# A hybrid backbone layer on eight cores: another order of loads, norms, keys and queries ahead of the attention

## Chip, cores and metric

The kernel runs on the 8 cores of one Trainium2 chip, one batch element per core. The time is the device time of the slowest core in microseconds.

## What is computed

One trunk layer: 2048 latent tokens of width 1024 per core, and 256 context tokens. Cut to what matters:

```
hx = x * (1 + scale_x) + shift_x            # x: (2048, 1024), from silu(c) @ w_ada + b_ada
hc = ctx * (1 + scale_c) + shift_c          # ctx: (256, 1024)
xc, bc, cc, gc, cq, ckv, kr, gm, g_conv, g_mla = split(hx @ w_in)
q  = rms_norm(cq, 256) @ w_uq               # 8 heads, 64 plain + 32 rotary columns
kn, v = rms_norm(ckv, 128) @ w_ukv          # 8 heads of 64 and 64, for latent and context tokens
att = softmax((qn @ kn.T + rope(qr) @ rope(kr).T) * 96 ** -0.5) @ v   # 2304 keys, no rope on context
y_conv = (silu(gc) * bc * conv3(cc * xc)) @ w_out_conv
y_mla  = (silu(gm) * att) @ w_out_mla
y = (sigmoid(g_conv) * y_conv + sigmoid(g_mla) * y_mla) @ w_o
out = layer_norm(2 ** 0.25 * x + gate_x * y)
```

## The kernel before

The program is written engine by engine, every order by hand, with semaphores. It has four parts; the change touches the first (`sync_0` ... `vector_0`) and the start and fills of the second (`tensor_1`, `vector_1`).

Part 0 works in five chunks `ci` of keys: chunk 0 is the context (256 tokens), chunks 1 to 4 are 512 latent tokens each. In the text x(n, hf) is half hf (4 of 8 slabs of 128 channels, 1 MB) of latent tokens n, so chunk ci reads x(ci-1, 0) and x(ci-1, 1). SP issues all loads in one queue: modulation weights `wa`, a stream of 512 KB weight pieces through three buffers `wst` (w0 to w5 of the input projection, u0 for keys and values, u1 and u2 for queries), context and x through buffers `xst` (`x_dma`, L390 to L399), rotary tables `tabk` and `tabq`, and later the copies of rotary keys into `kT` (`krot_dma`, L404). VectorE modulates the context (L717) and half of x(0) (L724), POOL the rest of x (`modulate`, L459 to L463) and adds the rotary terms (L471). TensorE's `compressed(ci, what)` (L606) makes one product of 8 matmuls each: what 0 is ckv, 1 the rotary key, 2 and 3 the halves of cq. `px_bank` puts it in one of banks 0 to 3. `sum_keys` and `sum_queries` (L632, L638) sum squares that ScalarE made (L506); ScalarE takes logarithm and Exp (L516, L519), VectorE multiplies (`norm_keys` L732, `norm_queries` L737). From the normed ckv come `keys` (L648) and `values` (L655), from the normed cq `queries` (L665); they go through banks 4 to 7 in a ring in the order of the list `UPS`. ScalarE copies even keys (L525) and values (L530), VectorE odd keys (L743), rotary terms (L752, L754) and queries (L762). Only queries of the first 512 tokens are made here, heads 0 to 3 inside chunk 2 and 4 to 7 behind the values of chunk 2.

Part 1 is the attention: 8 groups of four heads by 512 queries, 18 key chunks of 128 each, so 144 slots k. In a slot TensorE makes two score tiles (`scores`, L866), ScalarE two exponentials of 128 x 1024 (L825), TensorE the sums and products with the values (L884). Between the two score tiles of a slot TensorE makes a piece of other work, a fill: the list `FILL_ORDER` cuts the rest of the products (cq, xc, cc, bc), the keys and values of chunk 4, and the late queries into passes of 4 narrow matmuls, two passes per slot, three where the list says `:3`. One bank, `fill_ps`, holds the fill that runs; VectorE empties it (`fill_out`).

Parts 2 and 3 (L1074 on) make the rest of the projections, the gates, the output and the norm.

What comes just before the attention is written so in `tensor_1` and at the end of ScalarE's part 0:

```python
        scores(0)
        scores(1)
        pe.wait_ge(s_vt, 14)
        for k in range(NK):
```

Of the kernel before, what the change touches and what calls it, by code (L numbers as in the profile page):

```python
# [27 lines left out]
cc01:3 xc02 q14 cc02 q15 q16 q17 xc03 cc03 cq30 q20 q21 cq31 q22 q23 bc00 sq30 q24 bc01 q25 xc10 q26 q27 cc10 xc11:3 q30 q31 cc11:3 q32 q33 xc12:3  # L28
# [3 lines left out]
_k = 0  # L32
for _u in FILL_ORDER:
    _name, _, _slots = _u.partition(":")
    _what = _name[:-2]
    _each = 3 if _slots else 2
    for _c in range(0, PASSES[_what], _each):
        FILL_PARTS[_k] = (len(FILLS), _c, min(_c + _each, PASSES[_what]))
        _k += 1
    FILL_END[_k - 1] = len(FILLS)  # L40
    FILLS.append((_what, int(_name[-2]), int(_name[-1])))
# [7 lines left out]
SQUARE_AT = {3: ("cq", 2, 0), 20: ("cq", 2, 1), 59: ("cq", 3, 0), 65: ("cq", 3, 1)}  # L49
NORM_AT = {32: 2, 78: 3}  # L50
CONV_AT = {55: ((0, 0), (0, 1)), 61: ((0, 2),), 117: ((1, 0), (1, 1)), 121: ((1, 2),)}
# [18 lines left out]
for _p in range(1, 5):  # L70
    if _p in (2, 3):
        UPS.append(("sq", _p - 1, 0))
    if _p == 4:
        UPS += [("q", 1, h) for h in range(4, 8)]
    UPS += [("k", _p - 1, c) for c in range(4)]
    if _p < 4:
        UPS.append(("sk", _p, 0))
    if _p == 4:
        UPS.append(("sk", 4, 0))
# [18 lines left out]
KB = 1024  # L98


def build_program():
# [38 lines left out]
    s_xst = [sem("landed_xst%d" % i) for i in range(3)]  # L140
# [17 lines left out]
    s_vt = sem("values_by_act")  # L158
    s_t12 = sem("rotary_terms_by_dve")
# [76 lines left out]
    def stream_free_count(u):  # L236

        what, k = STREAM[u]
        if what in ("g", "b"):
            return s_gacc, k + 1 if what == "g" else 9  # L240
        by_act = [w == "u" or w == "w" and w_by_act(i) for w, i in STREAM[:u + 1] if w not in ("g", "b")]
        return (s_wca, sum(by_act)) if by_act[-1] else (s_wcp, len(by_act) - sum(by_act))
# [72 lines left out]
    xst = [sb("xst%d" % i, (149 + 8 * i) * KB, [128, 4, 512], F32) for i in range(3)]  # L315
# [24 lines left out]
    def x_use(n, hf):  # L340
        return 1 + 2 * n + hf
# [21 lines left out]
    def px_bank(ci, what):  # L363
        return bank(what if ci == 4 else (what + 2) % 4)
# [15 lines left out]
    def sync_0():  # L380
# [9 lines left out]
        def x_dma(n, hf):  # L390
            u = x_use(n, hf)
            if u == 3:
                sp.wait_ge(s_hxd, 8)
            elif u in (4, 5):
                sp.wait_ge(*hx_counts(1, 4 * (u - 4) + 2))
                sp.wait_ge(*hx_counts(1, 4 * (u - 4) + 3))
            elif u >= 6:
                sp.wait_ge(*hx_counts(1 + (u - 4) // 2, 4 * ((u - 4) % 2) + 3))
            sp.dma_start(out=xst[u % 3][:], in_=xT_d[n, :, 4 * hf:4 * hf + 4, :]).then_inc(s_xst[u % 3], 16)  # L399
# [41 lines left out]
    def gpsimd_0():  # L441
# [36 lines left out]
        for n in range(1, 4):  # L478
            for kc in range(8):
                modulate(n, kc)  # L480
            rotary(n)
        rotary(4)

    def scalar_0():
# [42 lines left out]
        def values(ci):  # L527
            for kt in range(KCH[ci][2], KCH[ci][2] + KCH[ci][3]):
# [22 lines left out]
        scale_up(1)  # L551
# [3 lines left out]
        scale_up(2)  # L555
# [15 lines left out]
    def tensor_0():  # L571
# [13 lines left out]
        def compressed(ci, what, between=None):  # L585
# [72 lines left out]
        def queries(ci, heads):  # L658
            pe.wait_ge(*u_cast_count(2))
# [19 lines left out]
        for ci in range(2, 4):  # L679
# [21 lines left out]
    def vector_0():  # L701
# [139 lines left out]
    def tensor_1():  # L841
# [105 lines left out]
    def vector_1():  # L947
# [84 lines left out]

        for k in range(NK):
# [487 lines left out]
```

## Time and profile before

| | us |
|---|---|
| median of 3 runs | 712.1 (711.72 to 712.21) |
| the profiled execution | 711.48 |
| its span, first to last instruction, slowest core (core 5) | 710.4 |
| spans of the eight cores | 706.6 to 710.4 |
| TensorE busy in the span | 665.5 |
| ScalarE busy | 417.8 |
| VectorE busy | 341.2 |
| POOL busy | 153.8 |

Times below are of core 5 and from the start of the span, where no other core is named. PE is TensorE's matmuls, PEld its weight loads, DVE VectorE, ACT ScalarE, POOL GpSimd, SP SyncE. L and a number is a line of the kernel before. A row of a timeline merges neighbouring instructions of one line: start, us from the first to the end of the last, and how many.

### The profile page before, as it was taken

Reading aid. Unit: us, or ns where it says so; the run is one execution under the profiler, and the core shown is the slowest. Engines: PE = TensorE matmul, PEld = TensorE weight load, DVE = VectorE, ACT = ScalarE, POOL = GpSimd, SP = SyncE. Lnnn points to the kernel's source line nnn. Section 1 sums busy time; section 2 is a strip of 40 time slices with the busy share of each in tenths; the row PEclk is TensorE's granted clock in tenths of the full one; section 3 lists DMA queues with packets and bytes.
Section 4 is the critical chain, followed back from the end, with each engine's and each line's share of the span. In section 5 each row is a group of like instructions: output and inputs, shape, how many; then the busy total and the mean of one; then the engine's idle time right before and its main releaser. Section 6 shows DMA issues by size and latency. Waiting matters only on the chain.

```text
span 710.4 us, 17522 instructions; the slowest of 8 cores (706.6 to 710.4 us)
## 1 busy us (share of the span) xinstructions
PE 665.5 (94%) x6879; PEld 309.8 (44%) x6879; DVE 341.2 (48%) x443; ACT 417.8 (59%) x502; POOL 153.8 (22%) x120
## 2 busy tenths in 40 slices
PE   2559889999999999999999999999999999999994
PEld 0023334545455545555544444444444444444442
DVE  0035723536346423325334655545345755665568
ACT  1037689999999999999997224433221232232125
POOL 1026520000002000000101443408202232233236
PEclk9999999999999999999999999999999999999998
DMA  8999950232202100000200676825601212222123
GB/s 232 338 327 317 263 126 2 62 91 66 70 5 66 58 2 3 3 3 2 91 3 31 188 232 219 253 86 143 183 2 60 89 60 89 69 80 89 60 90 148
DMA packets 21297, 76.40 MB, mean 108 GB/s; under 512 B 2401, under 2 KB 4961, under 8 KB 19042
## 3 DMA queue, kind: packets, MB, share of 16 engines
q1 hardware_dynamic: 21218, 75.28, 33.8%
q8 instruction: 58, 0.95, 0.5%
q14 instruction: 21, 0.17, 0.1%
HBM read 64.52 MB, written 8.39 MB: 103 GB/s over the span
## 4 chain that ended last, share of the span: by engine, by line
PE 84%; ACT 6%; DMA 4%; SPq 2%; issue 2%; DVE 1%; ACTq 0%; DVEq 0%
PE pb L866 16%; PE pb L1317 16%; PE pb L1074 14%; PE pb L884 12%; PE pb L1350 8%; PE pb L1326 8%; PE pb L923 5%; DMA xst<-x_t 4%; ACT pt L825 4%; PE pb L606 3%; PE pb L919 1%; PE pb L916 1%; SPq L383 1%; SPq L295 1%; PE pb L665 1%
## 5 line engine op out<-in xcount | busy, mean ns | idle before, releaser
L825 ACT ACTIVATE pt<-pb 128x1024 bf16<-128x1024 f32 x288 | 281.0, 1022 | 7.8 <-PE pb L866 3.9
L866 PE MATMUL pb<-qT,kT 128*32 128x512 bf16 x2304 | 181.6, 381 | 3.9 <-ACT pt L825 2.1
L1317 PE MATMUL pb<-hxT,wgt 128*128 128x512 bf16 x512 | 115.6, 379 | 0.0
L1074 PE MATMUL pb<-hxT,wbf 128*128 128x512 bf16 x448 | 96.9, 379 | 0.0
L884 PE MATMUL pb<-pt,vals 128*32 128x512 bf16 x1152 | 91.5, 380 | 0.0
L866 PEld LDWEIGHTS pb<-qT,kT 128*32 128x32 bf16 x2304 | 57.0, 95 | 75.9 <-issue 68.9
L1278 ACT ACTIVATE sgc<-pb 128x512 f32<-128x512 f32 x32 | 19.1, 597 | 104.4 <-PE pb L1317 99.8
L1317 PEld LDWEIGHTS pb<-hxT,wgt 128*128 128x128 bf16 x512 | 50.1, 98 | 60.4
L306 POOL CAST wbf<-wst 128x1024 bf16<-128x1024 f32 x11 | 11.6, 1081 | 276.4 <-PE pb L923 145.5
L1074 PEld LDWEIGHTS pb<-hxT,wbf 128*128 128x128 bf16 x448 | 43.8, 98 | 53.0 <-issue 0.4
L923 PE MATMUL pb<-hxT,wbf 128*32 128x512 bf16 x768 | 59.6, 379 | 0.0
L884 PE MATMUL pb<-pt,ones_bf 128*32 128x512 bf16 x576 | 59.3, 381 | 0.0
L1350 PE MATMUL pb<-wo_bf,merged 128*128 128x512 bf16 x256 | 57.2, 379 | 0.0
L1395 DVE TENSOR_TENSOR sgc<-pb,sgc 128x512 f32<-128x512 f32 x32 | 22.1, 691 | 55.3 <-PE pb L1326 52.4
L884 PEld LDWEIGHTS pb<-pt,vals 128*32 128x32 bf16 x1152 | 36.2, 97 | 28.1 <-issue 3.4
L304 ACT CAST wbf<-wst 128x1024 bf16<-128x1024 f32 x13 | 13.6, 1043 | 56.5 <-DMA wst<-w_blk 33.8
L1256 POOL TENSOR_TENSOR mv<-mv,consts 128x1 f32<-128x1 f32 x12 | 17.5, 1456 | 127.3 <-DVE mv L1425 127.3
L1278 ACT ACTIVATE sgl<-pb 128x512 f32<-128x512 f32 x32 | 19.1, 597 | 35.6 <-PE pb L1317 35.6
L1127 ACT ACTIVATE sgm<-pb 128x512 f32<-128x512 f32 x32 | 19.1, 597 | 32.9 <-PE pb L1074 30.7
L1350 PEld LDWEIGHTS pb<-wo_bf,merged 128*128 128x128 bf16 x256 | 25.0, 98 | 30.2
L1258 POOL TENSOR_TENSOR rr<-rr,lnb 128x1024 f32<-128x1024 f32 x12 | 32.7, 2727 | 17.3 <-ACT rr L1266 17.3
L576 PE MATMUL pb<-wa,cs 128*32 128x512 f32 x64 | 15.5, 1057 | 18.8 <-DMA wa<-w_ada 18.8
(141 smaller groups left out, 728.6 us busy)
## 6 DMA issues: line engine op xcount, KB each, us to landing
wst<-w_blk SPq DMA_DIRECT2D x40, 512.0 KB, 5.3
wa<-w_ada SPq DMA_DIRECT2D x8, 1024.0 KB, 17.2
xst<-x_t SPq DMA_DIRECT2D x8, 1024.0 KB, 13.0
out<-rr SPq DMA_DIRECT2D x15, 512.0 KB, 2.7
wst<-x SPq DMA_DIRECT2D x12, 512.0 KB, 3.8
wst<-w_ada SPq DMA_DIRECT2D x8, 512.0 KB, 4.3
wst<-w_o SPq DMA_DIRECT2D x8, 512.0 KB, 4.6
kT<-krot SPq DMA_DIRECT2D x8, 256.0 KB, 8.2
```

What stands on the lines that cost most here:

```text
L606: ins = pe.matmul(px_bank(ci, what)[:, :W], lhsT=wbf[what][:, kc * 128:(kc + 1) * 128], rhs=rhs, start=(kc == 0), stop=(kc == 7))
L825: act.activation(out=pt[i % 4][:], in_=Sps[(i + 1) % 2][:], func=AF.Exp, scale=SM_SCALE).then_inc(s_exp, 1)
L866: ins = pe.matmul(Sps[(i + 1) % 2][m:m + 32, j * 512:(j + 1) * 512], lhsT=kT[:, h0 + j, kt * 128 + m:kt * 128 + m + 32], rhs=qT[:, qc % 2, ...
L884: ins = pe.matmul(out[32 * h:32 * h + 32, :], lhsT=lhsT, rhs=pt[(2 * k + h // 2) % 4][:, (h % 2) * 512:(h % 2 + 1) * 512], start=(kt == 0) ...
L923: ins = pe.matmul(fill_ps[m:m + 32, :], lhsT=w[:, c * 128 + m:c * 128 + m + 32], rhs=hxT[:, c, b * 512:(b + 1) * 512], start=(c == 0), sto ...
L1074: ins = pe.matmul(out, lhsT=wbf[k % 5][:, kc * 128:(kc + 1) * 128], rhs=hxT[:, kc, n * 512:(n + 1) * 512], start=(kc == 0), stop=(kc == 7))
L1258: pool.tensor_tensor(out=rr[s][:], in0=rr[s][:], in1=lnb[:], op=ALU.add).then_inc(s_yp, 1)
L1278: act.activation(out=dst[m % 2][:], in_=gbank(m, t), func=AF.Sigmoid).then_inc(s_sig, 1)
L1317: ins = pe.matmul(gbank(m, t), lhsT=wgt[:, 2 * i + t, kc * 128:(kc + 1) * 128], rhs=hxT[:, kc, n * 512:(n + 1) * 512], start=(kc == 0), st ...
L1326: ins = pe.matmul(gbank(m, t), lhsT=wb[:, j, i * 128:(i + 1) * 128], rhs=src[:, j, n * 512:(n + 1) * 512], start=(j == 0), stop=(j == 3))
L1350: ins = pe.matmul(wbank(m, hf), lhsT=merged[n % 2][:, kc, (m % 4) * 128:(m % 4 + 1) * 128], rhs=wo_bf[:, kc, hf * 512:(hf + 1) * 512], sta ...
L1395: dve.tensor_tensor(out=gate[s][:], in0=gbank(m, t), in1=gate[s][:], op=ALU.mult).then_inc(s_mrg, 1)
```

## The change

- There are five buffers for x; the two new ones lie on the last modulation weights and where queries will be, so x(1,0) waits for the end of the modulation's products. The order on SP is x(1,0), x(1,1), tabk, u1, x(2,0), x(2,1), tabk, u2, tabq, x(3,0), x(3,1).
- The products of the context go to banks 0 and 1, those of chunk 1 to 2, 3, 0, 1. TensorE makes the context's keys ahead of chunk 1's first product. VectorE does the copy of the context's rotary key and its norm between the modulations of the two halves of x(0). ScalarE copies the context's even keys before it casts w2.
- The eight heads of queries stand together behind the values of chunk 2. ScalarE no longer scales u2; POOL does, after the rotary sum of chunk 2.
- Of the last four early values ScalarE copies two, VectorE two behind its last norm.
- The first fill (cq20, eight passes) is taken out of the slots: four passes stand before scores(1), four behind it. The other fills start at slot 1, and no slot has three passes.

The diff, cut to its core:

```diff
-cc01:3 xc02 q14 cc02 q15 q16 q17 xc03 cc03 cq30 q20 q21 cq31 q22 q23 bc00 sq30 q24 bc01 q25 xc10 q26 q27 cc10 xc11:3 q30 q31 cc11:3 q32 q33 xc12:3
+cc01 xc02 q14 cc02 q15 q16 q17 xc03 cc03 cq30 q20 q21 cq31 q22 q23 bc00 sq30 q24 bc01 q25 xc10 q26 q27 cc10 xc11 q30 q31 cc11 q32 q33 xc12
...
-SQUARE_AT = {3: ("cq", 2, 0), 20: ("cq", 2, 1), 59: ("cq", 3, 0), 65: ("cq", 3, 1)}
-NORM_AT = {32: 2, 78: 3}
+SQUARE_AT = {3: ("cq", 2, 0), 18: ("cq", 2, 1), 58: ("cq", 3, 0), 64: ("cq", 3, 1)}
+NORM_AT = {29: 2, 76: 3}
...
-        UPS += [("q", 1, h) for h in range(4, 8)]
+        UPS += [("q", 1, h) for h in range(8)]
...
-    if _p == 2:
-        UPS += [("q", 1, h) for h in range(4)]
...
-    xst = [sb("xst%d" % i, (149 + 8 * i) * KB, [128, 4, 512], F32) for i in range(3)]
+    xst = [sb("xst%d" % i, at * KB, [128, 4, 512], F32) for i, at in enumerate((149, 157, 165, 132, 140))]
...
+    X_USE = {(0, 0): (1, 1), (0, 1): (2, 1), (1, 0): (3, 1), (1, 1): (4, 1), (2, 0): (0, 2), (2, 1): (1, 2),
+             (3, 0): (2, 2), (3, 1): (4, 2)}
...
-        return bank(what if ci == 4 else (what + 2) % 4)
+        return bank(what if ci in (0, 4) else (what + 2) % 4)
...
+            if (n, hf) == (1, 0):
+                sp.wait_ge(s_modmm, 8)
+            elif (n, hf) == (2, 0):
                 sp.wait_ge(s_hxd, 8)
...
+            elif (n, hf) == (3, 1):
+                sp.wait_ge(*hx_counts(2, 7))
...
         x_dma(1, 0)
-        stream_dma(5)
         x_dma(1, 1)
         tabk_dma(1)
-        stream_dma(6)
-        tabq_dma(0)
+        stream_dma(5)
         x_dma(2, 0)
         x_dma(2, 1)
         tabk_dma(2)
+        stream_dma(6)
+        tabq_dma(0)
         x_dma(3, 0)
...
+            if n == 2:
+                u = STREAM_AT["u", 2]
+                pool.wait_ge(s_wst[u % 3], 16 * (u // 3 + 1))
+                pool.tensor_scalar(out=wuq_bf[:, 1, :], in0=wst[u % 3][:], scalar1=gq_sb[:, 1:2], scalar2=None,
+                                   op0=ALU.mult).then_inc(s_wcp, 1)
...
-            for kt in range(KCH[ci][2], KCH[ci][2] + KCH[ci][3]):
+            first = 12 if ci == 3 else KCH[ci][2]
+            for kt in range(first, KCH[ci][2] + KCH[ci][3]):
...
         rstd("sk", 0, rsk[:, :NCTX], 128.0)
+        even_keys(0)
         w_cast(2)
+        square_keys(1)
         w_cast(3)
-        square_keys(1)
-        even_keys(0)
...
-        scale_up(2)
...
+            elif ci == 1:
+                if what == 2:
+                    pe.wait_ge(s_ckvn, 1)
+                elif what == 3:
+                    pe.wait_ge(s_krc, 1)
...
         sum_keys(0)
+        keys(0)
         compressed(1, 0)
-        keys(0)
...
-            if ci == 2:
-                queries(1, range(4))
                 compressed(ci, 3)
-        queries(1, range(4, 8))
+        queries(1, range(8))
...
+        modulate(0)
+        modulate(2)
         dve.wait_ge(s_px, 2)
...
         norm_keys(0)
+        modulate(4)
+        modulate(6)
         odd_keys(0)
...
-            if ci == 2:
-                queries(range(4))
-        queries(range(4, 8))
+        queries(range(8))
         odd_keys(3)
         rotary_terms(4)
         norm_keys(4)
+        for kt in range(10, 12):
+            dve.wait_ge(s_vmm, kt + 1)
+            dve.tensor_copy(out=vals[:, kt, :], in_=up_bank(("v", 3, kt))).then_inc(s_vtd, 1)
...
         scores(0)
+        pe.wait_ge(s_vt, 11)
+        fill(0, 0, 4)
         scores(1)
-        pe.wait_ge(s_vt, 14)
+        fill(0, 4, 8)
+        pe.wait_ge(s_vt, 12)
+        pe.wait_ge(s_vtd, 2)
...
+        fill_out(0)
         for k in range(NK):
```

## Rows read from the trace of the kernel before

**Rows 1.** The page, part 2: busy tenths in 40 slices of 17.8 us.

```profile
PE   2559889999999999999999999999999999999994
...
DMA  8999950232202100000200676825601212222123
```

**Rows 2.** The chain of waits, in order of time: start us, us, what.

```profile
16.66 29.94 DMA xst<-x_t
...
49.24 3.57 PE pb L606 x8
...
82.76 1.73 PE pb L606 x8
...
99.56 0.43 PE pb L866 x8
```

**Rows 3.** Windows of core 5: stage, length, busy us and instructions by engine.

```profile
core 5: us, PE busy (x) PEld busy (x) DVE busy (x) ACT busy (x) POOL busy (x), PEclk, DMA share, GB/s
49.00:62.30 13.30, 13.05 (x49) 5.41 (x50) 3.52 (x7) 8.77 (x15) 6.28 (x9) 1.00 1.00 317
62.30:88.70 26.40, 23.57 (x102) 9.45 (x101) 20.46 (x32) 18.95 (x35) 15.59 (x19) 1.00 0.98 285
```

**Rows 4.** Timeline of POOL, 53 to 84 us; in brackets idle before and its releaser.

```profile
53.61 3.02 POOL L463 TENSOR_SCALAR hxT<-xst,mod 128x512 bf16<-128x512 f32 x4 [4.90 <-DMA xst<-x_t]
58.82 3.01 POOL L463 TENSOR_SCALAR hxT<-xst,mod 128x512 bf16<-128x512 f32 x4 [2.20 <-DMA xst<-x_t]
62.05 1.27 POOL L471 TENSOR_TENSOR krot<-t,t 64x512 bf16<-64x512 f32 x1 [0.21 <-POOL hxT L463]
66.05 6.01 POOL L463 TENSOR_SCALAR hxT<-xst,mod 128x512 bf16<-128x512 f32 x8 [2.73 <-DMA xst<-x_t]
```

**Rows 5.** Timeline of ScalarE, 90 to 382 us: groups of exponentials.

```profile
150.15 19.92 ACT L825 ACTIVATE pt<-pb 128x1024 bf16<-128x1024 f32 x20
170.25 35.21 ACT L825 ACTIVATE pt<-pb 128x1024 bf16<-128x1024 f32 x36 [0.18 <-PE pb L866]
...
241.94 59.96 ACT L825 ACTIVATE pt<-pb 128x1024 bf16<-128x1024 f32 x60
```

**Rows 6.** Timeline of SP: issue of x(1,0) and of x(1,1).

```profile
40.89 0.33 SPq L399 DMA_DIRECT2D xst<-x_t  x1
...
45.28 0.33 SPq L399 DMA_DIRECT2D xst<-x_t  x1
```

**Rows 7.** Timeline, 30 to 64 us: key weights, second modulations, context norm.

```profile
40.63 1.15 ACT L500 ACTIVATE wukv_bf<-wst,small_sb 128x1024 bf16<-128x1024 f32 x1 [3.99 <-DMA wst<-w_ukv]
...
46.70 1.38 DVE L724 TENSOR_SCALAR hxT<-xst,mod 128x512 bf16<-128x512 f32 x2 [2.13 <-DMA xst<-x_t]
...
48.57 0.42 DVE L732 TENSOR_TENSOR ckvn<-pb,rsk 128x256 bf16<-128x256 f32 x1
```

**Rows 8.** Timeline, 64 to 100 us: even keys, queries, last value, value copies.

```profile
76.67 2.00 ACT L525 CAST kT<-pb 64x512 bf16<-64x512 f32 x4
...
81.45 2.47 DVE L762 TENSOR_TENSOR qT<-pb,tabq 128x512 bf16<-128x512 f32 x4
...
88.28 0.38 PE L655 MATMUL pb<-wukv_bf,ckvn 128*128 128x512 bf16 x1 [0.34 <-ACT rsk L516]
...
88.76 2.03 ACT L530 CAST vals<-pb 128x512 bf16<-128x512 f32 x4
```

**Rows 9.** First exponentials and 92 to 94 us: core 5, then core 1.

```profile
90.66 1.97 ACT L825 ACTIVATE pt<-pb 128x1024 bf16<-128x1024 f32 x2
...
96.21 4.91 ACT L825 ACTIVATE pt<-pb 128x1024 bf16<-128x1024 f32 x5 [0.47 <-PE pb L866]
...
92.00:94.00 2.00, 2.00 (x24) 0.79 (x20) 0.00 (x0) 1.62 (x2) 0.79 (x1) 0.50 0.94 199
...
91.01 3.86 ACT L825 ACTIVATE pt<-pb 128x1024 bf16<-128x1024 f32 x4
95.14 4.91 ACT L825 ACTIVATE pt<-pb 128x1024 bf16<-128x1024 f32 x5 [0.28 <-PE pb L866]
...
92.00:94.00 2.00, 1.79 (x33) 0.89 (x36) 0.00 (x0) 2.00 (x4) 1.14 (x2) 1.00 0.94 202
```

More of the change, by code:

```diff
@@ L31 @@
 FILLS, FILL_PARTS, FILL_END = [], {}, {}
-_k = 0
+_k = 1
 for _u in FILL_ORDER:
@@ L36 @@
     _each = 3 if _slots else 2
[L37 to L40, printed above, removed]
+    if FILLS:
+        for _c in range(0, PASSES[_what], _each):
+            FILL_PARTS[_k] = (len(FILLS), _c, min(_c + _each, PASSES[_what]))
+            _k += 1
+        FILL_END[_k - 1] = len(FILLS)
     FILLS.append((_what, int(_name[-2]), int(_name[-1])))
@@ L139, in build_program @@
     s_modtp = sem("mod_transposed")
-    s_xst = [sem("landed_xst%d" % i) for i in range(3)]
+    s_xst = [sem("landed_xst%d" % i) for i in range(5)]
     s_hxd = sem("hx_by_dve")
@@ L240, in stream_free_count @@
             return s_gacc, k + 1 if what == "g" else 9
-        by_act = [w == "u" or w == "w" and w_by_act(i) for w, i in STREAM[:u + 1] if w not in ("g", "b")]
+        by_act = [w == "u" and i < 2 or w == "w" and w_by_act(i) for w, i in STREAM[:u + 1] if w not in ("g", "b")]
         return (s_wca, sum(by_act)) if by_act[-1] else (s_wcp, len(by_act) - sum(by_act))
@@ L390, in x_dma @@
         def x_dma(n, hf):
-            u = x_use(n, hf)
-            if u == 3:
+            if (n, hf) == (1, 0):
+                sp.wait_ge(s_modmm, 8)
+            elif (n, hf) == (2, 0):
                 sp.wait_ge(s_hxd, 8)
[L394 to L399, printed above, removed]
+            elif (n, hf) == (2, 1):
+                sp.wait_ge(*hx_counts(1, 2))
+                sp.wait_ge(*hx_counts(1, 3))
+            elif (n, hf) == (3, 0):
+                sp.wait_ge(*hx_counts(1, 6))
+                sp.wait_ge(*hx_counts(1, 7))
+            elif (n, hf) == (3, 1):
+                sp.wait_ge(*hx_counts(2, 7))
+            b = X_USE[n, hf][0]
+            sp.dma_start(out=xst[b][:], in_=xT_d[n, :, 4 * hf:4 * hf + 4, :]).then_inc(s_xst[b], 16)
         def tabk_dma(n):
@@ L554, in scalar_0 @@
         rstd("sq", 1, rsq[:], 256.0)
[L555 removed]
+        scale_up(1)
         for ci in range(2, 4):
@@ L593, in compressed @@
                     pe.wait_ge(s_ckvn, ci)
-                elif what == 1 and ci == 1:
-                    pe.wait_ge(s_krc, 1)
                 elif what == 1:
                     pe.wait_ge(s_t12, 2 * (ci - 1))
-                elif ci >= 2:
+                else:
                     pe.wait_ge(s_cqn, 2 * (ci - 2) + what - 1)
@@ L719, in vector_0, with modulate @@
                               scalar2=shift, op0=ALU.mult, op1=ALU.add).then_inc(s_hxd, 1)
-        for kc in range(0, 8, 2):
-            u = x_use(0, kc // 4)
+        def modulate(kc):
+            b, use = X_USE[0, kc // 4]
             shift, scale = hx_cols(kc, 0)
-            dve.wait_ge(s_xst[u % 3], 16 * (u // 3 + 1))
-            dve.tensor_scalar(out=hxT[:, kc, 0:512], in0=xst[u % 3][:, kc % 4, :], scalar1=scale, scalar2=shift,
+            dve.wait_ge(s_xst[b], 16 * use)
+            dve.tensor_scalar(out=hxT[:, kc, 0:512], in0=xst[b][:, kc % 4, :], scalar1=scale, scalar2=shift,
                               op0=ALU.mult, op1=ALU.add).then_inc(s_hxd, 1)
@@ L887, in sums, with fill @@
                 ins.then_inc(s_pv, 1)
-        def fill(k):
-            r, c0, c1 = FILL_PARTS[k]
+        def fill(r, c0, c1):
             what, a, b = FILLS[r]
@@ L934, in tensor_1 @@
                 if k in FILL_PARTS:
-                    fill(k)
+                    fill(*FILL_PARTS[k])
                 scores(2 * k + 3)
```

20 lines of the change are left out of this document (8 added, 12 removed).

## The prediction

> **What bounds the kernel now.** I read the busy tenths first [rows 1]. From slice 6 on TensorE is at nine tenths or more to the last slice; only the first six slices, about 107 us, have room, and there the DMA line reads nines. So the change can act on that start and on what lies beside the exponentials.
>
> The chain of waits comes second [rows 2]. It goes through one transfer of x issued at 16.66 that lands at 46.6, with nearly 13 MB ahead of it in one queue, then through TensorE. The first product of chunk 1 takes 3.57 us for 8 matmuls, after TensorE had stood idle for 6 us; later ones take 1.73.
>
> Third, the stages [rows 3]. From 49.0 to 62.3 the DMA share is 1.00 and TensorE is busy 13.05 of 13.30, partly slow and partly waiting inside products. From 62.3 to 88.7 TensorE is busy 23.57 of 26.40: 2.8 idle, in small waits for ScalarE and VectorE. POOL's rows [rows 4] show what ended the earlier stage: it modulates the second half of chunk 2 of the products (x 1,1) from 58.82 to 61.83, at once after the landing, and the product that needs the last piece ends at 62.3. The landing of x(1,1) is the bound there.
>
> Fourth, the attention [rows 5]. Exponentials on ScalarE run back to back, one per 0.977 us (36 in 35.21 us, less the last one's 1.02, over 35). A key chunk takes two, 1.953 us. TensorE's part is 9 steps of 0.216 (8 matmuls, two steps, take 0.43 [rows 2]) = 1.94 us. Both engines are level: one more pass in a slot shows at once. From the last exponential to the end nothing is touched.
>
> **Loads.** The one queue is filled from start to 70 us, and the rows of x follow in order of issue. Before, x(1,0), u1, x(1,1) land in this order; x(1,1) is 1.5 MB behind x(1,0): 53.61 to 58.82, 5.2 us or 3.5 us per MB [rows 4]. x(2,0) is 3.5 MB behind x(1,0) at 66.05, 12.4 us, again 3.55 per MB. After, x(1,1) is issued near 37.5 instead of 45.28 [rows 6], straight behind x(1,0), so u1's 0.5 MB falls out: 57.1, 1.7 earlier (1.5 to 2.1). x(2,0) is then 2.75 MB behind x(1,0): 63.4, 2.7 earlier. x(2,1) lands 3.3 later, 66.7; tab_k, u2, tab_q and x(3,0), 2 MB, bring 73.8, and x(3,1) 77.1, as before. x(1,0)'s new wait, for the modulation's products, is over before SP is past the weights ahead of it; it frees x(1,1) from POOL. u1 waits for the cast of the key weights, which ends at 41.8 [rows 7], while the queue still holds 3 MB. x(3,1) waits for POOL's last piece of x(1), at 60; behind it on SP stand tab_k, the rotary copies, tab_q and weights, none of them due before 85.
>
> **Context inside chunk 1.** Norm and keys of the context move into the hole before 49.24 [rows 7]: the norm (0.42) after VectorE's first two modulations, 45.1 to 45.5, keys to 46.6. VectorE's last two modulations still start at their landing, 46.7. The product of chunk 1 no longer waits for the norm. This frees 2.5 to 4.5 us of TensorE, and I cost it at nothing: TensorE ends chunk 1 near 56.3, has the first half of (2,0) by 57.2, and then waits for x(1,1): POOL 57.1 to 60.1, product done at 60.6. Without that cover it would be worth the 2.5. So this point goes from 62.3 to 60.6.
>
> **From 60.6 to the first scores.** I walk the same instructions by their durations [rows 8]. Product (2,1) 62.35; ScalarE's four even keys (2.0) hold the logarithm to 64.05 and so the last value to 64.55; the rest of chunk 2 68.0, since four queries (1.9) are gone from it. Product (3,0) needs POOL's second half of x(2): 66.7 + 3.0 = 69.75, ends 70.2. Keys with the wait for the logarithm 72.2, product (3,1) 73.9, values 75.7. Some 4 us are won there, of which 1.9 are only moved. Queries: ScalarE's value copies run 75.9 to 77.9, VectorE's norms end 77.2, then its eight rotary products take 8 x 0.69 = 5.5, to 82.8. TensorE has four banks ahead of it, so its eighth query ends at 80.7 (VectorE's fourth at 80.1), where work alone (3.5) would give 80.1. The product (4,0) runs to 82.4 under VectorE's last four; x(3,1) is ready at 80.1. Keys 83.3, product (4,1) 85.0, sum, logarithm, last value 86.7 against 88.66: **1.95 us** earlier. The bounds: 0 if the block of eight queries gives all back, 3.2 if the queue holds the 317 GB/s of the first stage against 285 [rows 3], 0.6, and a quarter of the 2.8 of small waits goes, 0.65.
>
> The second query weight goes to POOL: twice a modulation of 0.755 [rows 4] = 1.5 us, between 71 and 72.5, behind u2's landing at 69.4 and its own rotary sum and ahead of x(3,0) at 73.8, where POOL would wait anyway. Its range is 1.15 (ScalarE's time for the same shape [rows 7]) to 2.5 (twice POOL's sum of two tensors, 1.27 [rows 4]); queries start at 76.6, so nobody waits. Were POOL late by more than 1 us, product (4,0) would be next.
>
> **Two values on VectorE.** ScalarE copies four values (2.03 us) between its last Exp and its first exponential, 90.66 [rows 8, 9]. Now two: 86.95 to 88.0; TensorE's first scores, behind the last value, end at 87.65. VectorE's two start behind its last norm, 87.7 to 89.1, and nobody needs them before 89.85. First exponential 87.95: 2.7 earlier in all, **0.75** from this.
>
> **The fill around the first scores.** Before, the first four exponentials of the slowest core start from 90.66 on and the fifth at 96.21, 5.55 later; back to back it is 3.9. Core 1 needs 4.13. The granted clock tells the two apart: 0.50 on core 5 from 92 to 94, 1.00 on core 1 [rows 9]. Five of the eight cores show the lower level (1.2 of 2.4 GHz) there, after TensorE waited 1.2 us for ScalarE's first exponential. The new fill puts 8 passes (1.72 us) into that wait. Its wait for the third-last value (87.55) holds scores(1): fill 87.7 to 88.55, scores to 89.0, second exponential 89.1, third 90.4, fifth 92.35, 4.4 after the first: **1.15** gained on core 5. Bounds: 0 (core 1) and a loss of 1.3 if fill and scores run at half clock there. Five keys' fills behind it are paced by VectorE's two copies as now; nothing changes there.
>
> The Trainium skill, "TensorE: Matmul & The Clock Gate", Part 1, says that the throttled clock is the default and that activity releases it, so idling puts it back. By that the filled wait should keep the clock, and five cores agree with it; three with the same wait kept theirs.
>
> **No slots of three passes.** Four units had two slots with 3 passes: 8 x 0.216 = 1.7 us more than ScalarE's pace. The rows show it: 60 exponentials in 59.96 us are 0.999 each, 20 in 19.92 are 0.995, against 0.977 [rows 5]: 59 x 0.022 + 19 x 0.018 = **1.65 us**. Eight passes of the first unit leave the slots, so all still end in slot 142. Bounds 1.2 to 1.7.
>
> **Sum.** 1.95 + 0.75 + 1.15 + 1.65 = 5.5. The profiled execution took 711.48 (span 710.4 and 1.1 around it): 705.98. The median of the runs is 0.6 above it: **706.6 us**.
>
> **Rivals.**
> 1. The queries' block gives it all back. VectorE needs 5.5 us in a row where TensorE needs 3.5, and odd keys and rotary terms of the last chunk queue behind. For: VectorE is busy 20.46 of 26.40 there [rows 3], and the block leaves it no piece to run ahead. Against: product (4,0) covers 1.7. The 1.95 is gone: 708.6. That x lands no earlier is the same number: the transfers share 16 engines, and an earlier issue buys nothing unless they go in order; the landings speak for order.
> 2. The start gains nothing or loses: the lower clock falls on fill and scores(1), with the second exponential behind. 0 to 1.3 lost in place of 1.15 gained: 707.8 to 709.0. For: five cores fall there now. Against: the wait shrinks to under 0.5.
> 3. Slower. The place is TensorE from 57 to 87: it now waits for x at 57 to 60 and for VectorE at 77 to 80. If its clock falls there, every product of 8 matmuls costs 3.57 in place of 1.73 [rows 2], 1.84 more. It decides from 7.5 us lost, four products at the lower level: 714 and above. Against: TensorE waited as much before, and the granted clock is recorded as 1.00 from 49 to 88.7 [rows 3], though the 3.57 in there is the pace of 1.2 GHz, so that the pace of the matmuls is the better witness.
>
> By the skill's same page and part, idling between bursts of matmuls is what brings the lower clock back; that is rival 3, and the trace does not bear it out before 90 us.
>
> **How the numbers follow.** Forecast 0.62, with its own range 705.2 to 707.9; rival 1 0.18, rival 2 0.12, rival 3 0.04; 0.04 for faster than 705, where landings and waits all fall well. The range from 704.3 to 709.0 takes in all but rival 3 and the far ends. Within 0.2% of 712.1, about what a measurement of this kernel can tell from no change, is 710.7 to 713.5: 0.04, if rivals 1 and 2 fall together. Faster 0.92, slower 0.04.
>
> **What would show it.** Right: POOL's second x(1) modulations start near 57; a product (2,0) that ends near 60.6; the last early value near 86.7; first exponential near 88, the fifth 4.4 later at a granted clock of 1.00; no group of exponentials over 0.98 apiece between 120 and 370. Wrong: TensorE waiting for VectorE's query products over 1 us, keys of the last chunk waiting for banks, or a granted clock of 0.5 between 57 and 92. Most would hang on the order of landings.

## The result and the profile after

Six runs of the changed kernel, taken in turn with six of the kernel before, gave a median of **715.8 us** (714.92 to 718.78) against 711.39 (710.41 to 712.21). The ratio is 1.0071 with a 95% interval of 1.0049 to 1.0093: slower, where faster was forecast, and outside the range of 704.3 to 709.0. Some executions show a slower state, with one die at a lower clock; all ratios here leave these out, the medians count them.

The page of the kernel after, its lines for the engines, TensorE's busy tenths and the two groups that matter (busy us, mean ns | idle before them):

```profile
span 716.5 us, 17520 instructions; the slowest of 8 cores (709.6 to 716.5 us)
PE 669.5 (93%) x6879; PEld 312.2 (44%) x6879; DVE 341.7 (48%) x445; ACT 416.5 (58%) x499; POOL 156.4 (22%) x121
PE   3678899999998999998999999999999999999994
L840 ACT ACTIVATE pt<-pb 128x1024 bf16<-128x1024 f32 x288 | 281.0, 1023 | 16.2 <-PE pb L881 13.7
L937 PE MATMUL pb<-hxT,wbf 128*32 128x512 bf16 x768 | 61.6, 384 | 6.8 <-DVE qT L984 4.0
```

The busy tenths [rows 1] hardly show the loss: a stall of 3 us in a slice of 17.9 leaves a nine or an eight. The idle column does. The exponentials stand idle for 16.2 us in all, where the same group (L825) had 7.8 in the kernel before. And one group of matmuls, the fills at L937, waits 6.8 us, 4.0 of them for VectorE's write of `qT`. That is a wait which the forecast does not contain.

**The start went nearly as forecast.** Rows of the timeline from 61 to 101 in the kernel after: POOL and ScalarE of core 1, behind the first dots the first exponentials of core 5, behind the second TensorE's clock on core 1 (window, length, busy us by engine, granted clock, DMA share, GB/s):

```profile
61.86 3.01 POOL L465 TENSOR_SCALAR hxT<-xst,mod 128x512 bf16<-128x512 f32 x4 [0.24 <-DMA xst<-x_t]
70.07 2.84 POOL L487 TENSOR_SCALAR wuq_bf<-wst,small_sb 128x1024 bf16<-128x1024 f32 x1 [0.24 <-POOL krot L473]
72.90 3.01 POOL L465 TENSOR_SCALAR hxT<-xst,mod 128x512 bf16<-128x512 f32 x4
87.30 1.06 ACT L538 CAST vals<-pb 128x512 bf16<-128x512 f32 x2
88.25 1.04 ACT L840 ACTIVATE pt<-pb 128x1024 bf16<-128x1024 f32 x1
...
87.64 1.04 ACT L840 ACTIVATE pt<-pb 128x1024 bf16<-128x1024 f32 x1
89.10 1.03 ACT L840 ACTIVATE pt<-pb 128x1024 bf16<-128x1024 f32 x1 [0.42 <-PE pb L881]
90.39 1.94 ACT L840 ACTIVATE pt<-pb 128x1024 bf16<-128x1024 f32 x2 [0.27 <-PE pb L881]
92.60 8.26 ACT L840 ACTIVATE pt<-pb 128x1024 bf16<-128x1024 f32 x8 [0.27 <-PE pb L881]
...
57.00:66.00 9.00, 7.20 (x24) 2.44 (x23) 4.88 (x8) 5.88 (x10) 7.95 (x10) 0.81 0.99 329
61.00:63.00 2.00, 2.00 (x6) 0.73 (x5) 1.58 (x3) 2.00 (x5) 1.76 (x3) 0.50 0.93 303
```

POOL is through x(1,1) near 60.1, it starts on the first half of x(2) at 61.9, ScalarE copies two values, and the first exponential of core 5 starts at 87.64, 3.0 earlier than in [rows 9] (87.95 was forecast). Over the eight cores the first exponential is 1.0 to 3.7 earlier, 2.6 in the mean. One thing differs from the forecast: from 57 to 66 the granted clock is 0.81 on cores 1 and 3 and 1.00 on the other six, as it was on all eight before. With a stretch at 0.50 near 61, cores 1 and 3 have their first exponential 1.0 later than the other six (88.0 against 87.1 in the mean), and core 1 is the slowest core. From the last exponential on nothing changed: core 1 takes 327.8 us from its copy of the gate to the end in both kernels.

**The loss lies between the first exponential and that copy.** By core, 0 to 7, this stretch was 290.7, 290.0, 291.1, 289.9, 291.1, 292.0, 290.7, 290.9 us; now it is 294.6, 300.5, 297.1, 296.5, 295.2, 297.9, 295.6, 297.8. ScalarE's timeline shows where on core 1, the slowest; the brackets hold its idle time and the releaser:

```profile
132.17 7.93 ACT L840 ACTIVATE pt<-pb 128x1024 bf16<-128x1024 f32 x8 [1.09 <-PE pb L881]
...
230.44 1.02 ACT L840 ACTIVATE pt<-pb 128x1024 bf16<-128x1024 f32 x1 [3.03 <-PE pb L881]
232.40 1.02 ACT L840 ACTIVATE pt<-pb 128x1024 bf16<-128x1024 f32 x1 [0.93 <-PE pb L881]
234.07 4.05 ACT L840 ACTIVATE pt<-pb 128x1024 bf16<-128x1024 f32 x4 [0.65 <-PE pb L881]
...
331.71 1.02 ACT L840 ACTIVATE pt<-pb 128x1024 bf16<-128x1024 f32 x1 [3.82 <-PE pb L881]
333.44 21.74 ACT L840 ACTIVATE pt<-pb 128x1024 bf16<-128x1024 f32 x22 [0.70 <-PE pb L881]
```

These six are 10.2 us, and the stretch grew by 10.5. The first and the third place are on every core with about the same size (1.09; 2.97 to 3.82). The second differs: 0.28, 3.03, 0.56, 1.94, 0.83, 3.12, 0.84, 1.39 us on cores 0 to 7. So there are two mechanisms. (Most cores have two smaller waits like the second, near 125 and 358, up to 0.81 and 1.30.)

**Mechanism 1: VectorE's order by hand.** VectorE runs a list in program order: in slot k it first empties the fill bank of the unit that has just ended (`fill_out`), then does the work that two tables put at slot k, `ATTEND_AT` (divide the sums of a finished group, `attend`) and `GATE_AT` (a term of the gate). The change shifts the ends of the fills, from three slots earlier at the start (q11 from 21 to 18) to one slot later behind the middle (q37 from 113 to 114), and the tables keep these two entries. All engines of core 1 around 329:

```profile
323.41 0.69 DVE L984 TENSOR_TENSOR qT<-pb,tabq 128x512 bf16<-128x512 f32 x1 [1.25 <-PE pb L933]
324.02 3.35 DVE L1044 RECIPROCAL den<-den 128x256 f32<-128x256 f32 x2
324.62 0.62 PE L933 MATMUL pb<-cqn,wuq_bf 128*32 128x512 bf16 x8
327.55 1.29 DVE L1048 TENSOR_TENSOR attT<-att_f,den 128x512 bf16<-128x512 f32 x2 [0.17 <-DVE den L1044]
328.76 0.68 DVE L984 TENSOR_TENSOR qT<-pb,tabq 128x512 bf16<-128x512 f32 x1
329.70 1.05 PE L937 MATMUL pb<-hxT,wbf 128*32 128x512 bf16 x8 [2.95 <-DVE qT L984]
```

The query q37 is complete in the fill bank at 325.2, but its output stands in slot 114 now, behind `attend(5)` of slot 113, which takes 4.7 us. The next fill needs the only fill bank and waits 2.95, and everything behind it on TensorE, the next scores first, waits with it. Before, the same output stood in slot 113, where it comes ahead of `attend`. At 131.02 the same happens with a gate term (1.27 us, slot 17) and the output of q11, now in slot 18; it costs 1.07.

**Mechanism 2: TensorE pauses with nothing to wait for.** TensorE of core 1 around 226, the stretches behind it (columns as above), and last the same fill on core 0:

```profile
226.09 0.61 PE L937 MATMUL pb<-hxT,wbf 128*32 128x512 bf16 x6
229.51 0.39 PE L937 MATMUL pb<-hxT,wbf 128*32 128x512 bf16 x2 [2.81 <-issue]
...
227.00:229.00 2.00, 0.00 (x0) 0.00 (x0) 0.00 (x0) 0.41 (x1) 0.00 (x0) 1.00 0.18 66
229.00:231.00 2.00, 1.49 (x22) 1.32 (x26) 0.00 (x0) 0.56 (x1) 0.00 (x0) 0.85 0.07 18
231.00:233.00 2.00, 2.00 (x26) 1.59 (x20) 0.00 (x0) 1.07 (x2) 0.00 (x0) 0.50 0.00 0
...
224.94 1.07 PE L937 MATMUL pb<-hxT,wbf 128*32 128x512 bf16 x8
```

A fill of eight matmuls breaks off behind the sixth, and the profile names no releaser. On seven cores the break is behind this same sixth matmul, 0.34 to 2.81 us long; on core 0 the eight matmuls take 1.07 in one piece, where a fill takes 0.62. That points at the instruction stream, not at data. The page counts 58 packets with 0.95 MB on a queue called instruction, 16 KB each; TensorE's 6879 matmuls and 6879 loads make 237 instructions per packet, if they all are its own. The DMA view of core 1 from 226 to 228, then of core 0 from 222 to 224 (queue, kind: packets, MB, share of 16 engines):

```profile
q1 hardware_dynamic: 119, 0.41, 56.9%
q8 instruction: 1, 0.02, 5.9%
...
q1 hardware_dynamic: 145, 0.52, 97.8%
q8 instruction: 1, 0.02, 2.9%
```

Core 1's instruction packet took 5.9% of 32 engine-us, 1.9 us, and core 0's 0.9. But the lateness counts more than the length. By the trace's packet records it ends at 228.1 on core 1, and TensorE goes on at 229.5; on cores 3 and 7, where it takes 0.9 as on core 0, it ends at 226.7 and 224.9, and TensorE goes on at 228.2 and 226.4, after pauses of 1.72 and 1.17. On seven cores TensorE goes on 1.4 to 1.6 us behind the packet's end (core 6: 0.9). And the packet is late: it starts 8.7 to 10.5 us behind the one before it. On core 1 it stands in the middle of three 512 KB weight loads: they run from 221 to 228. In the kernel before the loads of this place run from 226 to 233, and the instruction packets of that core lie just beside them, at 224 to 226 and 232 to 234; TensorE has no pause there. Cores 0, 3, 4 and 7 of the kernel before have a small one at this place (exponentials idle for 0.44 to 0.71 near 234), again 1.3 to 1.6 behind a packet's end. The change moved the product whose end releases those loads against the stream of instructions.

The Trainium skill, "Runtime: NRT & Kernel Launch", Instruction fetch mechanics, says that an engine's instructions are streamed in blocks of 16 KiB, 256 instructions each, and that crossing a boundary is mostly hidden. The size of the packets here agrees; in the worst place of this kernel a pause of 2.81 us stands beside it, and the measured time decides.

**The clock follows.** The granted clock in the windows is 0.85 from 229 to 231, behind the pause, and 0.50 from 231 to 233, and core 1's next exponentials wait 0.93 and 0.65 more. Core 1 (3.03, then 0.93 and 0.65) and core 5 (3.12, then 1.02) show it at 226, cores 1, 2 and 7 at 330. The Trainium skill, "TensorE: Matmul & The Clock Gate", Part 1, has idling bring back the lower clock; here that happens behind these stalls on some cores, and near 60, where the forecast had put it, on cores 1 and 3.

### The profile page after: what moved, and what is told of

Read it like the earlier page. It is cut to its first block, busy times and chain, and to the rows that moved or that the text cites. A ratio compares the mean times of both kernels' runs of the same rounds, so it can differ in the third digit from the quotient of the medians.

```text
span 716.5 us, 17520 instructions; the slowest of 8 cores (709.6 to 716.5 us)
## 1 busy us (share of the span) xinstructions
PE 669.5 (93%) x6879; PEld 312.2 (44%) x6879; DVE 341.7 (48%) x445; ACT 416.5 (58%) x499; POOL 156.4 (22%) x121
## 4 chain that ended last, share of the span: by engine, by line
PE 86%; DMA 7%; DVE 2%; issue 2%; ACT 1%; SPq 1%; POOL 0%; DVEq 0%; ACTq 0%; POOLq 0%
PE pb L881 17%; PE pb L1336 15%; PE pb L1093 14%; PE pb L899 13%; PE pb L1369 8%; PE pb L1345 8%; PE pb L937 6%; DMA wst<-w_blk 4%; DMA xst<-x_t 3%; PE pb L616 1%; PE pb L933 1%; PE pb L930 1%; SPq L380 1%; PE pb L676 1%; DVE den L1044 0%
## 5 line engine op out<-in xcount | busy, mean ns | idle before, releaser
L840 ACT ACTIVATE pt<-pb 128x1024 bf16<-128x1024 f32 x288 | 281.0, 1023 | 16.2 <-PE pb L881 13.7
L937 PE MATMUL pb<-hxT,wbf 128*32 128x512 bf16 x768 | 61.6, 384 | 6.8 <-DVE qT L984 4.0
L937 PEld LDWEIGHTS pb<-hxT,wbf 128*32 128x32 bf16 x768 | 24.3, 97 | 25.0 <-issue 9.4
```

The lines of the kernel that those rows point to most:

```text
L840: act.activation(out=pt[i % 4][:], in_=Sps[(i + 1) % 2][:], func=AF.Exp, scale=SM_SCALE).then_inc(s_exp, 1)
L937: ins = pe.matmul(fill_ps[m:m + 32, :], lhsT=w[:, c * 128 + m:c * 128 + m + 32], rhs=hxT[:, c, b * 512:(b + 1) * 512], start=(c == 0), sto ...
```

## The experiments

All kernels compute the whole layer. Kernels e1 to e4 were timed beside 13 runs of the kernel before, 710.07 us, and e5, e6, e8 and e9 beside 20 runs, 709.94 us. "Stretch" is from the first exponential to the copy of the gate.

**e1: only VectorE's list mended.**

```diff
-ATTEND_AT = {..., 113: (5, 0, 4), ...
+ATTEND_AT = {..., 114: (5, 0, 4), ...
-GATE_AT = {16: (0,), 17: (1,), ...
+GATE_AT = {16: (0,), 19: (1,), ...
```

> The kernel after, with two entries of VectorE's hand-written list moved: the reciprocals of group 5 from slot 113 to 114, gate term 1 from slot 17 to 19. Theory 1 (the fills moved by two slots or one, VectorE's list stayed, so that a query product waits in the one fill bank behind 4.6 us of other VectorE work): the waits of TensorE for VectorE at 131 us (1.07) and at 327 us (2.95) go, with what the lower clock cost behind the second; 711.0 to 712.5 in place of 715.8. The pause of TensorE at 226 us (0.3 to 3.1 by core) stays, since it waits for nothing that the trace shows. Rival (something of the product part, its banks or its two values on VectorE, slows the attention): still 715 to 716.

Measured: 708.95 us, ratio 0.9985 (0.9976 to 0.9995), 2 us below the range that was expected. The stretches are 289.9 to 293.7, 5.0 shorter in the mean of the cores. ScalarE and TensorE of core 1:

```profile
127.56 8.85 ACT L840 ACTIVATE pt<-pb 128x1024 bf16<-128x1024 f32 x9 [0.18 <-PE pb L881]
...
308.04 35.39 ACT L840 ACTIVATE pt<-pb 128x1024 bf16<-128x1024 f32 x36 [0.17 <-PE pb L881]
...
224.11 0.39 PE L937 MATMUL pb<-hxT,wbf 128*32 128x512 bf16 x2 [0.89 <-issue]
```

Both waits for VectorE are gone: the exponentials run through at 131 and 329 (9 and 36 without a break). Two numbers in two tables are worth 1.0071 less 0.9985, 0.86% or 6.1 us, more than the 4.1 of the two stalls by themselves. The rest fits the lower clock behind them and other pause sizes on the slowest core, which this run doesn't separate. The pause behind the sixth matmul stays, 0.28 to 1.93 on seven cores, and there are others near 145 and 353 (up to 1.51 and 1.58). Mechanism 2 is a separate one.

**e2: the change without its new slots.** The products, loads and the fill around the first scores as changed; slots of three passes and their tables as before.

```diff
-_k = 1
+_k = 4
-cc01 xc02 ... xc11 q30 q31 cc11 q32 q33 xc12
+cc01:3 xc02 ... xc11:3 q30 q31 cc11:3 q32 q33 xc12:3
```

> The kernel after with the fills in the slots of before: start at slot 4, the four units with three passes again, VectorE's squares, norms and convolutions in their old slots. The first fill stays around the first scores. Theory 1: no wait of TensorE for VectorE over 0.5 us in the attention. Theory 2 (the pause at 226 us comes from instructions that arrive behind three weight loads in a row, so it hangs on the slot in which these fall): it is gone or elsewhere. Together only the gains of the start are left, 2.7 to 3.9: 707.5 to 708.7. Rival (product part slows the attention): 713 or more.

Measured: 706.35 us, 0.9949 (0.9934 to 0.9963), 1.2 below the range that was expected; stretches of 289.66 to 290.20, no stall of 0.5 us or more. With the old slots the change is worth 3.7 us. The whole loss sits in the new slots.

**e4: the counterpart, the kernel before with the new slots alone** (and the fill around the first scores, which belongs to their numbering).

```diff
-_k = 0
+_k = 1
-cc01:3 xc02 ... xc11:3 q30 q31 cc11:3 q32 q33 xc12:3
+cc01 xc02 ... xc11 q30 q31 cc11 q32 q33 xc12
```

> The kernel before with the new slots alone: first fill around the first scores, the others from slot 1, no slot with three passes, squares, norms and convolutions as in the kernel after. Loads, norms, keys, queries and the four values on ScalarE are those of before. Theories 1 and 2: the waits for VectorE near 131 and 329 us are there (4.0 together), and a pause of 0.3 to 3 near 229; less 1.65 for the slots of three passes and 0 to 1.15 at the start: 713 to 716. Rival (the product part is to blame): 708.5 to 710.

Measured: 716.78 us, 1.0091 (1.0074 to 1.0108), 0.8 above the range that was expected; stretches of 295.2 to 298.6. On core 1:

```profile
132.62 7.93 ACT L826 ACTIVATE pt<-pb 128x1024 bf16<-128x1024 f32 x8 [1.09 <-PE pb L867]
...
327.60 1.02 ACT L826 ACTIVATE pt<-pb 128x1024 bf16<-128x1024 f32 x1 [3.82 <-PE pb L867]
```

The same two waits appear without any of the other edits, and a pause near 230 on seven cores (0.84 to 2.20). e2 and e4 multiplied give 1.0040, a little under the 1.0071 of the whole; the bounds of the two (1.0008 to 1.0071) reach that of the change.

**e3: e1 with the loads drawn apart.** SP holds two of the three weight loads that are issued together near 219, each until a query's fill is done.

```diff
         for at in range(STREAM_AT["w", 9], PRE_D1):
+            if at in (24, 25):
+                sp.wait_ge(*fill_free(FILL_AT["q", 2, at - 20], True))
             stream_dma(at)
```

> As the run with the two moved list entries, and SP holds the second and third of the three weight loads that come together at 220 us until the fills q24 (slot 71) and q25 (slot 76) are done. Theory 2: the pause of TensorE at 226 us shrinks to 0.3 or less on every core, and the slowest core gains 0.5 to 3: 708 to 710. Rival (the pause comes from its place in TensorE's own stream, whatever the queues carry): it stays at 0.3 to 3.1, and the time is that of the run with the list alone.

Measured: 707.07 us, 0.9958 (0.9944 to 0.9973), 0.9 below the range that was expected, which had counted on a slower e1. No core pauses at 226 any more; core 1 runs 31 exponentials from 198.51 to 228.73. The instruction packet of this place now starts 6.9 to 7.9 us behind the one before it, where it was 8.0 to 9.8 in e1. Those at 145 (up to 2.06) and 353 (up to 1.57), at which nothing was edited, stay.

```profile
198.51 30.22 ACT L842 ACTIVATE pt<-pb 128x1024 bf16<-128x1024 f32 x31 [0.22 <-PE pb L883]
```

POOL's three casts follow the same product as in e1 (3.01 us at 214.54 on core 1, 215.56 in e1), so it is the loads and not the casts that matter.

**e6: e1 with the three loads held as one block**, some 25 us later: they are issued between 241 and 245, not near 236 as was expected. If a cluster of loads is the cause, the pause has to move to where the cluster meets an instruction packet; if only the place at 226 is, it has to vanish.

```diff
+            if at == 23:
+                sp.wait_ge(*fill_free(FILL_AT["q", 2, 5], True))
             stream_dma(at)
```

> VectorE's list moved as before; all three loads that came together at 220 us are held as one block until the fill q25 is done (slot 76, about 236 us). Theory 2: nothing at 226; the block is as dense as before, so a pause of up to 3 us can come within some 8 us behind 236, if TensorE's next instructions are fetched there, and else none; 707 to 709. Rival (place in the stream): the pause stays at 226.

Measured: 707.68 us, 0.9972 (0.9961 to 0.9983). None at 226, and on cores 0, 2 and 4 a new one at about 253 (ScalarE idle for 1.81, 0.99, 0.72). TensorE of core 0, and the DMA view of its stretch 248 to 250, behind the block of loads:

```profile
252.17 0.61 PE L901 MATMUL pb<-pt,vals 128*32 128x512 bf16 x7 [1.43 <-issue]
...
q1 hardware_dynamic: 137, 0.47, 60.6%
q8 instruction: 1, 0.02, 3.0%
```

The pause moved with the block, on three of the eight cores. These three have the latest packet there: it starts 9.8, 9.0 and 8.4 us behind the one before it, and 7.5 to 8.2 on the five cores without a pause.

**e5: all of it mended.** e3, the gate terms one at a time, and two more loads of the next part held.

```diff
-GATE_AT = {16: (0,), 19: (1,), 21: (2,), 25: (3, 4), 32: (5, 6), 35: (7,), 39: (8,)}
+GATE_AT = {16: (0,), 19: (1,), 21: (2,), 25: (3,), 30: (4,), 32: (5,), 34: (6,), 36: (7,), 39: (8,)}
         for u in range(PRE_D1, len(STREAM)):
+            if u in (27, 28):
+                sp.wait_ge(*fill_free(FILL_AT["bc", 1, u - 27], True))
             stream_dma(u)
```

> VectorE's list moved and the loads of the 220 us group held apart as in the earlier run, and two more groups apart: gate terms 4 and 6 in slots of their own (30 and 34), so that the loads of the gate weights come one by one around 141 us, and the loads 27 and 28 held until the fills bc10 (slot 130) and bc11 (slot 134). Theory 2: the pauses near 145 us (0.3 to 2.1) and near 353 us (0.5 to 1.6) go too, first exponential to gate copy is 288.5 to 289.5 on every core, and the time is 705 to 706.3. Rival (the pauses have their place in the stream): they stay at 145 and 353, the time is that of the earlier run, 707.

Measured: **705.61 us** (704.9 to 705.91), 0.9944 (0.9930 to 0.9958), faster than both kernels. Stretches of 289.1 to 290.3; no pause at 145, 226 or 353, small ones left at 124 (up to 1.08) and 164 (up to 0.62). It is the forecast's kernel with most of its hidden costs gone, and it tells what the last term was really worth. On four cores the stretch is longer than the 288.5 to 289.5 that was expected. ScalarE's large groups on core 3, e5:

```profile
164.09 35.23 ACT L842 ACTIVATE pt<-pb 128x1024 bf16<-128x1024 f32 x36 [0.18 <-PE pb L883]
...
234.75 36.25 ACT L842 ACTIVATE pt<-pb 128x1024 bf16<-128x1024 f32 x37 [0.17 <-issue]
...
306.77 35.38 ACT L842 ACTIVATE pt<-pb 128x1024 bf16<-128x1024 f32 x36 [0.18 <-PE pb L883]
```

and those of e2, which has the slots of three passes, on the same core:

```profile
89.42 7.71 ACT L840 ACTIVATE pt<-pb 128x1024 bf16<-128x1024 f32 x8 [0.27 <-PE pb L881]
...
162.22 35.21 ACT L840 ACTIVATE pt<-pb 128x1024 bf16<-128x1024 f32 x36 [0.18 <-PE pb L881]
...
233.94 71.84 ACT L840 ACTIVATE pt<-pb 128x1024 bf16<-128x1024 f32 x72
305.96 35.17 ACT L840 ACTIVATE pt<-pb 128x1024 bf16<-128x1024 f32 x36 [0.18 <-PE pb L881]
```

The 144 exponentials from 164.09 to 306.77 take 142.68 us in e5 and 143.74 (162.22 to 305.96) in e2: 1.06 gained. Of the other 72 before them e5 loses 0.27 (73.07 from 91.02, against 72.80 from 89.42), and from the last group to the gate's copy 0.26. Together 0.53 in place of 1.65. In the mean of the eight cores the stretch is 0.4 shorter, and the medians differ by 0.7, the ratios by 0.0005 with intervals that overlap, so the time alone shows no gain. That a pass taken out of a slot of three found room in another slot only in part is a reading of these rows; no run tried it.

**e8: e2 with the old order of loads.**

```diff
+        stream_dma(5)
...
-        stream_dma(5)
+        stream_dma(6)
+        tabq_dma(0)
...
-        stream_dma(6)
-        tabq_dma(0)
```

> The kernel with the old slots, and on SP u1 again ahead of x(1,1), u2 and tab_q ahead of x(2,0), with the five buffers and everything else as there. By the prediction's step on the loads: x(1,1) is modulated 1.6 to 1.9 later, about 58.8, the first exponential comes 1.5 to 2 later, and the time is 708 to 708.4 in place of 706.35. Rival (TensorE's order is what gains, the landings were not the bound): the same time within 0.5.

Measured: 708.61 us, 0.9985 (0.9975 to 0.9995). POOL starts x(1,1) at 57.6 (core 1) and 57.9 (core 5), in e5, e6 and e9 on these cores at 55.3 to 55.9, and the first exponentials start at 87.4 to 90.1, in e9 at 84.5 to 87.4. The order of loads is worth 2.3 us against e2 by the medians and 2.6 by the ratios. Part of it is clock. TensorE of core 5 from 57 to 66, e8, then e2:

```profile
57.00:66.00 9.00, 6.94 (x17) 2.12 (x16) 3.81 (x6) 4.87 (x8) 5.29 (x7) 0.62 0.98 332
...
57.00:66.00 9.00, 7.92 (x36) 3.44 (x36) 5.87 (x9) 7.75 (x14) 7.26 (x10) 1.00 1.00 312
```

With TensorE's new order and the old order of loads the granted clock there is 0.62 or 0.81 on all eight cores; in e2 it is 1.00 on all, in e5, e6 and e9 it is 0.81 on eight cores of 24. Those eight have their first exponential 1.4 later than the other sixteen in the mean (86.9 against 85.6). So the landing, 1.6 to 1.9 later by the forecast's step, and the clock behind it share the 2.3 to 2.6, and no run separates them.

**e9: e2 without a fill around the first scores.** The first fill goes back into slots 0 to 3.

```diff
-_k = 4
+_k = 0
...
-        pe.wait_ge(s_vt, 11)
-        fill(0, 0, 4)
         scores(1)
-        fill(0, 4, 8)
```

> The kernel with the old slots and also the first fill back in slots 0 to 3, so that only the loads, norms, keys, queries and the two values on VectorE are changed against before. By the prediction: first exponential as in the run with the old slots, first to fifth exponential 4.1 to 5.6 in place of 4.4, so 706.3 to 707.5; if the lower clock comes on no core there, the fill around the first scores gains nothing or loses 0.3.

Measured: 706.18 us, 0.9952 (0.9937 to 0.9967), not to be told from e2. ScalarE of core 5, e9, where e2 on the same core has a first exponential of 1.04, then idle times of 0.42, 0.27 and 0.27 as above:

```profile
84.50 4.12 ACT L840 ACTIVATE pt<-pb 128x1024 bf16<-128x1024 f32 x4
88.89 7.77 ACT L840 ACTIVATE pt<-pb 128x1024 bf16<-128x1024 f32 x8 [0.28 <-PE pb L881]
```

The fifth exponential comes 4.40 after the first on seven cores of e9, and 4.96 with the fill, on every core. Only core 6 of e9 shows the slow start (5.8, at a lower clock). So 706.18 is just below the 706.3 to 707.5 that was expected.

**e7: POOL's scaling in another form**, in e1.

```diff
-                pool.tensor_scalar(..., scalar1=gq_sb[:, 1:2], scalar2=None, op0=ALU.mult)
+                pool.tensor_scalar(..., scalar1=gq_sb[:, 1:2], scalar2=0.0, op0=ALU.mult, op1=ALU.add)
```

> The list of VectorE corrected as in the experiment e1_dve_list, and POOL's scaling of the second query weight (128x1024) written with two operations (multiply by the scale, add 0.0) as its modulations are, in place of one. In the changed kernel this one instruction took 2.84 to 2.85 us, where two modulations of 128x512 with two operations take 1.51. Theory A, the form with one operation is the slow one: the instruction takes 1.4 to 1.6 us. Theory B, the 1024 columns or the source are what costs, whatever the form: 2.7 us or more. By both nobody waits for it, so the time of the kernel is that of e1_dve_list, 709 us within 1 us.

```profile
69.21 1.11 POOL L487 TENSOR_SCALAR wuq_bf<-wst,small_sb 128x1024 bf16<-128x1024 f32 x1 [0.24 <-POOL krot L473]
71.53 3.01 POOL L465 TENSOR_SCALAR hxT<-xst,mod 128x512 bf16<-128x512 f32 x4 [1.21 <-DMA xst<-x_t]
```

1.11 us in place of 2.84 (1.12 and 2.85 at most on the eight cores), with an addition of zero more; 1.4 to 1.6 was expected of it. It is the form with a single operation that is slow here, and POOL waits for x(3,0) again instead of holding it up. The kernel's one time is 710.84 us, above the 709 within 1 that was expected; its slowest core, 0, has a wait of 3.22 near 355, at a place of mechanism 2.

## Why the prediction missed

By its own steps:

- **Loads, products, two values on VectorE (1.95 + 0.75): right in the main.** Forecast for core 5 was the first exponential 2.7 earlier; it came 3.0 earlier, 2.6 in the mean of the cores; the last early value was ready at 86.6 (86.7 forecast). e9, which has these edits alone, is 3.8 us faster than the kernel before by the medians and 3.4 by the ratio. e8 shows that most of it, 2.3 to 2.6, hangs on the order of loads, and that a part of this is the clock near 60, which the forecast did not price into the term. The block of eight queries did not give it back: it started at 76.7 on core 5 (76.6 forecast), and rival 1 falls.
- **POOL's second query weight: its size was wrong, its consequence nil.** 2.84 us against 1.5, beyond the bound of 2.5. The bound came from rows of other forms. The long scaling put the modulation of x(3,0) at 72.90, and nobody waited.
- **The fill around the first scores: 1.15 was mis-sized, it is 0.** From first to fifth exponential it took 4.96 where 4.4 was forecast. On the five cores that had needed 5.06 to 5.55 that is 0.1 to 0.6 gained; on the three with 4.13 or 4.14 before, 0.8 lost; over the eight nothing is gained. And e9 has 4.40 on seven cores with no fill at all: the wait is short enough there in most cases without it, probably because ScalarE copies two values in place of four, which no run tried alone. The clock was at 1.00, as the forecast said, and the gain was still not the fill's.
- **"Five keys' fills behind it ...; nothing changes there": slightly wrong.** They stand earlier now, and the first 24 exponentials behind the fifth take 24.49 in e5, 24.17 in e2 (core 3).
- **"No slots of three passes", 1.65: the step that failed.** It counted TensorE's passes per slot and held that all fills "still end in slot 142" (the last ended in slot 141 before, and ends in 142 now). It never asked in which slot each of them ends on the way there, and what VectorE does in that slot. The ends move, VectorE's tables do not, and two outputs fall behind 4.7 and 1.3 us of other work while the single fill bank is held. That costs 4.1 us and more (e1: 6.1 by the ratios, 5.0 in the mean of the stretches), and TensorE's pause beside the weight loads, which the new slots bring or lengthen, costs another 0.3 to 4.6 by core (3.03, 0.93 and 0.65 on core 1) (e3, e6). Even without both, the term is 0.4 to 0.7 (e5 against e2).
- **Rival 3, the slower side, had the wrong place for most of the loss.** It looked for lost clock between 57 and 87 and priced it at 714 or more. The clock did fall there, on cores 1 and 3 (0.81 from 57 to 66), and cost about 1 us, not the 7.5 from which the rival decides. The time passed 714 through stalls in the attention of which no rival spoke; the lower clock came behind them as an addition. That the number of this rival fits is luck. Its reading of the trace was too narrow as well: the forecast says that no lower clock shows before 90 us, which is so of core 5 alone; from 49 to 51 the granted clock of the kernel before is 0.50 on cores 0, 2, 4, 6 and 7. The 0.04 on slower had no ground: the attention of 290 us was treated as untouched but for one term, with an edit to every slot in it.

The sum without the failed step and with the fill at 0 is 2.7. e2 and e9 gave 3.7 and 3.8 against their kernel before by the medians; the 1.0 more is within what the forecast had allowed for the product phase (3.2 in place of 1.95), and the faster run from first to fifth exponential of e9 belongs to it too.

What stays open: that the pauses are late instructions is inferred, from the same instruction on all cores, from TensorE going on 1.2 to 1.6 us behind the end of a 16 KB packet at nearly every pause of these kernels, from the packet coming earlier and the pause going when loads are drawn apart (e3, e5), and from the pause moving with the block of loads (e6). No record shows TensorE's buffer of instructions, and no run changed the instruction stream alone. Why the packet is later on some cores than on others was not tried.

## What to carry to other kernels

When work is shifted between slots, redo the count on every engine that runs a list written by hand: for each shifted end, what stands ahead of it in the same slot on the engine that empties the bank, and who holds the only buffer meanwhile. A pause of TensorE that the profile puts down to nothing, at the same instruction on several cores and behind a cluster of loads, can be tried by drawing the loads apart; that costs a wait on SP's queue and was worth 1.9 us here (708.95 to 707.07). And take one edit at a time to its price: the fill at the first scores read well and was worth nothing, the order of loads brought 2.3 to 2.6 us. And read the granted clock on every core: near 60 it was 1.00 on core 5 and 0.50 on core 1.

## What the runs showed of the hardware

A scaling on POOL (128x1024, fp32 to bf16, a factor per partition) took 2.84 us with one operation and 1.11 with a second one that adds zero, on all eight cores within 0.01. TensorE stopped for up to 2.81 us inside a fill whose data were all there, and on seven cores went on 1.4 to 1.6 us behind the end of a 16 KB instruction packet that started 8.7 to 10.5 us behind the one before it, among weight loads; with the loads drawn apart that was 6.9 to 7.9 us, and the stop was gone. And stalls of 3 us in a stream that had run at clock 1.00 brought a lower granted clock behind them on some cores (0.50 from 231 to 233 on core 1), which added 0.7 to 1.6 us each.
